# Output projection of a decoder layer as three products of rounded parts and rests

**Trace summary.** One profiled execution on the slowest core, in us unless ns is written; L12 is line 12 of the kernel. 1 busy time (PEld: TensorE's weight loads), 2 busy tenths in 40 slices (PEclk: granted clock), 3 DMA queues, 4 the chain that ended last, 5 costly groups with the idle time before them and its releaser, 6 DMA issues.

```text
span 1019.4 us, 13639 instructions
## 1 busy us (share of the span) xinstructions
PE 938.7 (92%) x4274; PEld 668.7 (66%) x4274; DVE 729.2 (72%) x1239; ACT 653.3 (64%) x842; POOL 601.0 (59%) x255
## 2 busy tenths in 40 slices
PE   6999699999998999999999899999999998999920
PEld 2666475545454777777777677777777776777720
DVE  0559957525846787878878778787878877778627
ACT  2354245622224788878888778888888886888721
POOL 1317052000003788878888658888887885688735
PEclk9999799999999899999999999999999999999965
DMA  9460003490162699999999999999999999899553
GB/s 350 178 213 27 0 1 135 169 380 30 42 247 81 230 377 358 360 357 359 366 364 368 359 349 372 350 372 361 356 356 365 363 363 360 324 352 372 150 148 131
DMA packets 52527, 275.01 MB, mean 270 GB/s; under 512 B 10472, under 2 KB 11240, under 8 KB 26640
## 3 DMA queue, kind: packets, MB, share of 16 engines
q1 hardware_dynamic: 34704, 232.86, 59.5%
q0 software_dynamic: 16048, 39.90, 15.5%
q10 hardware_dynamic: 1744, 1.86, 0.6%
HBM read 257.77 MB, written 33.57 MB: 286 GB/s over the span
## 4 chain that ended last, share of the span: by engine, by line
PE 81%; DVE 8%; DMA 6%; ACT 2%; issue 2%; POOL 1%; SPq 0%; ACTq 0%; POOLq 0%; DVEq 0%
PE bank L1435 73%; PE bank L1440 8%; DMA W<-in_w_e_up 4%; DVE sel L1075 2%; DVE top L1069 2%; DVE sh_acc L1419 1%; DMA rel<-in_rel_bias 1%; ACT w_hi L867 1%; DMA yr<-y_rows 1%; DMA y_rows<-y,idx_u 0%; DVE bn L1405 0%; DVE oh L1252 0%; DVE xgT_lo L1325 0%; DVE w_lo L1309 0%; DVE sh_acc L1402 0%
## 5 line engine op out<-in xcount | busy, mean ns | idle before, releaser
L1309 DVE TENSOR_TENSOR w_lo<-W,w_hi 128x2048 fp32r<-128x2048 f32 x128 | 296.2, 2319 | 113.4 <-ACT w_hi L867 113.2
L622 POOL TENSOR_TENSOR w_lo<-W,w_hi 128x1024 fp32r<-128x1024 f32 x64 | 218.1, 3408 | 112.0 <-ACT w_hi L922 112.0
L867 ACT ACTIVATE w_hi<-W 128x2048 fp32r<-128x2048 f32 x128 | 244.8, 1915 | 57.5 <-PE bank L1435 49.1
L1435 PE MATMUL bank<-w_hi,xgT_hi 128*96 128x512 f32 x512 | 209.1, 408 | 2.9 <-issue 1.7
L1435 PE MATMUL bank<-w_hi,xgT_lo 128*96 128x512 f32 x512 | 204.6, 400 | 0.0
L1435 PE MATMUL bank<-w_lo,xgT_hi 128*96 128x512 f32 x512 | 203.2, 397 | 0.0
L606 POOL DMA_INDIRECT y_rows<-y,idx_u x64 | 193.6, 3024 | 14.6 <-issue 9.1
L600 POOL DMA_INDIRECT xg<-x_rows,idx_u x64 | 110.9, 1733 | 23.6 <-issue 19.0
L922 ACT ACTIVATE w_hi<-W 128x2048 fp32r<-128x2048 f32 x64 | 122.3, 1911 | 0.0
L1435 PE MATMUL bank<-w_hi,hT_hi 128*128 128x512 f32 x256 | 106.1, 414 | 2.8 <-POOL w_lo L622 2.8
L1435 PEld LDWEIGHTS bank<-w_hi,xgT_hi 128*96 128x96 f32 x512 | 84.1, 164 | 36.9 <-issue 2.6
(11 more groups left out here) (219 smaller groups left out, 1323.8 us busy)
## 6 DMA issues: line engine op xcount, KB each, us to landing
W<-in_w_e_gate SPq DMA_DIRECT2D x64, 1024.0 KB, 10.6
W<-in_w_e_up SPq DMA_DIRECT2D x64, 1024.0 KB, 17.5
W<-in_w_e_down SPq DMA_DIRECT2D x64, 1024.0 KB, 11.8
w_chan<-in_w_chan SPq DMA_DIRECT2D x4, 1024.0 KB, 26.3
y_rows<-zeros POOLq DMA_DIRECT2D x8, 512.0 KB, 7.6
w_out_sb<-in_w_out SPq DMA_DIRECT2D x2, 2048.0 KB, 8.3
yr<-y_rows SPq DMA_DIRECT2D x8, 512.0 KB, 6.7
xT<-in_xT SPq DMA_DIRECT2D x4, 512.0 KB, 11.2
```

What stands on the lines that cost most here:

```text
L622: pool.tensor_tensor(Wd_lo[s][:, 1, :], Wd[s][:, 1, :], d_hi(n)[:, 1, :], ALU.subtract).then_inc(d_lo_p, 1)
L867: act.activation(gu_hi(n, j), half(Wgu[(n + 2) % SLOTS], j), ACT.Copy).then_inc(gu_his, 1)
L1309: dve.tensor_tensor(half(Wgu_lo[s], j), half(Wgu[s], j), gu_hi(n, j), ALU.subtract).then_inc(gu_los, 1)
L1435: return pe.matmul(dst, lhsT, rhs, start=start, stop=stop)
```

**Timings so far.**

| | before |
|---|---|
| median of three runs | 1021.38 us (1016.83 to 1022.94) |
| profiled execution, its own time | 1021.21 us |
| its span in the profile | 1019.4 us |
| granted TensorE clock, mean | 0.965 |
| TensorE (PE) busy | 938.7 us, 92% |
| VectorE (DVE) busy | 729.2 us, 72% |
| ScalarE (ACT) busy | 653.3 us, 64% |
| GpSimd (POOL) busy | 601.0 us, 59% |
| the chain that ended last | PE 81%, DVE 8%, DMA 6%, ACT 2% |
| output projection | first product at 206.2 us, last at 267.1 us |
| first product of the routed experts | 320.2 us |

**Task.**

```python
def hybrid_layer(x, mem, w_in, ...):
    ...
    y_a = dsa_attention(...)      # 8 heads, 512 columns
    y_b = short_conv(...)         # 256 columns
    y_c = memory_attention(...)   # 256 columns
    mix = jnp.concatenate([y_a, y_b, y_c], axis=-1) @ w_out      # 512x1024 by 1024x1024
    x = layer_norm(ALPHA * x + mix, ln1_g, ln1_b)
    ffn = moe_ffn(x, w_router, router_bias, w_e_gate, ...)       # 8 of 64 experts per token, and a shared one
    return layer_norm(ALPHA * x + ffn, ln2_g, ln2_b)
```

**Change tried.** Both operands of the output projection are split: the high part is the float32 value rounded to fp32r by ScalarE, the rest is the difference, taken by VectorE in place over the original. Each float32 product becomes three fp32r products: high by high, high by rest, rest by high. The rounded weights lie at 48 to 80 KB and the rounded mix at 80 to 96 KB, over the slots of experts 0 and 1, so these experts' loads move behind the last projection tile. Weight pieces 4 to 7 are rounded within the attention's units 3 to 6. The four tiles of blocks 0 and 1 are computed together, first all their products of pieces 4 to 7, then those of pieces 0 to 3, and block 0 is turned and its router logits computed behind all four.

```diff
 FILLS_V = (
-    + [("mo", 0, 0), ("mo", 0, 1)] + [f for b in range(1, TB) for f in (("mo", b, 0), ("x1T", b - 1, 1), ("mo", b, 1))]
+    + [("mo", 0, 0), ("mo", 0, 1), ("mo", 1, 0), ("mo", 1, 1), ("x1T", 0, 1)]
+    + [f for b in (2, 3) for f in (("mo", b, 0), ("x1T", b - 1, 1), ("mo", b, 1))]
...
+    w_out_lo = at("w_out_lo", 0, DK, D, dt=F32R)
+    w_out_hi = at("w_out_hi", 48, DK, D, dt=F32R)
+    mixT_hi = at("mixT_hi", 80, DK, T, dt=F32R)
+    mixT_lo = at("mixT_lo", 112, DK, T, dt=F32R)
...
+    def hi_place(k):
+        return (k - 4) % DK
...
     # SyncE
-        sp.wait_ge(s_filled, NO_S["ya", 3] + 1)
-        load_first(0)
-        load_first(1)
         for b in range(TB):
+            if b == TB - 1:
+                sp.wait_ge(v_filled, NO_V["mo", TB - 1, 1] + 1)
+                load_first(0)
+                load_first(1)
             sp.wait_ge(ln1, LN * (b + 1))
             sp.dma_start(x1_rows[:, b, :], X[:, b, :]).then_inc(x1_stored, 16)
...
     # ScalarE
+        def out_weights_rounded(k):
+            act.activation(w_out_hi[:, hi_place(k), :], w_out[:, k, :], ACT.Copy).then_inc(wo_his, 1)
+        def mix_rounded(k):
+            act.activation(mixT_hi[:, hi_place(k), :], mixT[:, k, :], ACT.Copy).then_inc(mix_his, 1)
         for i, (q, g) in enumerate(units):
             if i and i + 1 < len(units):
                 att_exps(i + 1)
+            if 3 <= i <= 6:
+                wait_dma(act, "w_out_high")
+                out_weights_rounded(i + 1)
...
+        for k in (4, 5, 6, 7):
+            mix_rounded(k)
         latent_out(*units[-1])
         for m in range(4):
+            bk = full_s(act, ("ya", m))
+            act.activation(mixT_hi[:, hi_place(m), :], bk[:, :], ACT.Copy).then_inc(mix_his, 1)
             empty(("ya", m), mixT[:, m, :])
+        wait_dma(act, "w_out_low")
+        for k in range(4):
+            out_weights_rounded(k)
...
     # VectorE
         wait_dma(dve, "x")
+        def mix_rest(n, k):
+            dve.wait_ge(mix_his, n + 1)
+            dve.tensor_tensor(mixT_lo[:, k, :], mixT[:, k, :], mixT_hi[:, hi_place(k), :], ALU.subtract).then_inc(mix_los, 1)
+        def out_weights_rest(n, k):
+            dve.wait_ge(wo_his, n + 1)
+            dve.tensor_tensor(w_out_lo[:, k, :], w_out[:, k, :], w_out_hi[:, hi_place(k), :], ALU.subtract).then_inc(wo_los, 1)
+        for n, k in enumerate((4, 5, 6, 7)):
+            out_weights_rest(n, k)
+        for n, k in enumerate((4, 5, 6, 7)):
+            mix_rest(n, k)
+        for m in range(4):
+            emptied_s(dve, ("ya", m))
+            mix_rest(4 + m, m)
+        for k in range(4):
+            out_weights_rest(4 + k, k)
...
         for b in range(TB):
             residual(b, 0)
-            if b:
+            if b >= 2:
                 x1_half(b - 1)
-            if b >= 2:
                 route(b - 2)
             residual(b, 1)
+            if b == 1:
+                x1_half(0)
             first_norm(b)
...
     # TensorE
+        def output_part(bk, b, j, first):
+            ks = (4, 5, 6, 7) if first else (0, 1, 2, 3)
+            cols, rows = slice(j * 512, (j + 1) * 512), slice(b * P, (b + 1) * P)
+            for k in ks:
+                if b == j == 0:
+                    done = ks.index(k) + 1 + (0 if first else 4)
+                    pe.wait_ge(mix_los, done)
+                    pe.wait_ge(wo_los, done)
+                mm(bk[:, :], mixT_hi[:, hi_place(k), rows], w_out_hi[:, hi_place(k), cols], first and k == 4, False)
+                mm(bk[:, :], mixT_hi[:, hi_place(k), rows], w_out_lo[:, k, cols], False, False)
+                last = mm(bk[:, :], mixT_lo[:, k, rows], w_out_hi[:, hi_place(k), cols], False, k == 3)
+            return last
         def output(b, j):
             bk = fill_v(pe, ("mo", b, j))
-            for n, k in enumerate((4, 5, 6, 7, 0, 1, 2, 3)):
-                if n == 4 and b == j == 0:
-                    wait_dma(pe, "w_out_low")
-                    emptied_s(pe, ("ya", 3))
-                last = mm(bk[:, :], mixT[:, k, b * P:(b + 1) * P], w_out[:, k, j * 512:(j + 1) * 512], n == 0, n == DK - 1)
-            last.then_inc(v_filled, 1)
+            output_part(bk, b, j, True)
+            output_part(bk, b, j, False).then_inc(v_filled, 1)
...
-        output(0, 0)
-        output(0, 1)
+        early = [(b, j, fill_v(pe, ("mo", b, j))) for b in range(2) for j in range(2)]
+        for b, j, bk in early:
+            output_part(bk, b, j, True)
+        for b, j, bk in early:
+            output_part(bk, b, j, False).then_inc(v_filled, 1)
         wait_dma(pe, "rt")
-        for b in range(1, TB):
+        x1_transposed(0)
+        router_logits(0)
+        for b in range(2, TB):
             output(b, 0)
             x1_transposed(b - 1)
             output(b, 1)
```

More of the change, by code:

```diff
@@ L263, in build @@
     ln1 = sem("ln1")
+    wo_his, wo_los = sem("wo_his"), sem("wo_los")
+    mix_his, mix_los = sem("mix_his"), sem("mix_los")
     root1 = sem("root1")
@@ L1625, in _ @@
             last.then_inc(s_filled, 1)
-        wait_dma(pe, "w_out_high")
         pe.wait_ge(conv, 2 * CONV)
         emptied_s(pe, ("yc", 1))
+        def output_part(bk, b, j, first):
[10 more added lines that the diff above has]
+            return last
         def output(b, j):
             bk = fill_v(pe, ("mo", b, j))
-            for n, k in enumerate((4, 5, 6, 7, 0, 1, 2, 3)):
-                if n == 4 and b == j == 0:
-                    wait_dma(pe, "w_out_low")
-                    emptied_s(pe, ("ya", 3))
-                last = mm(bk[:, :], mixT[:, k, b * P:(b + 1) * P], w_out[:, k, j * 512:(j + 1) * 512], n == 0, n == DK - 1)
-            last.then_inc(v_filled, 1)
+            output_part(bk, b, j, True)
+            output_part(bk, b, j, False).then_inc(v_filled, 1)
         def x1_transposed(b):
```

**Estimate beforehand.** TensorE was taken to set the time where the change acts. A saving of 10.4 us less charges of 3.2, 1, 1.4 and 1.5 us left about 3 us gained: 1018 us, range 1011 to 1024.

**Outcome.** Run time went down by 0.72%.

| | before | after |
|---|---|---|
| median time | 1020.45 us (16 executions, 1015.11 to 1023.88) | 1012.37 us (16 executions, 1008.43 to 1017.64) |
| ratio | | 0.9928, 95% interval 0.9909 to 0.9947 |
| profiled execution, its own time | 1021.21 us | 1009.54 us |
| its span | 1019.4 us | 1007.8 us |
| mean granted clock in it | 0.965 | 0.972 |

The kernel became 0.7% faster, 7.3 us by the ratio and 8.1 us by the medians. The two profiled executions differ by 11.6 us, more than the medians, so the pair of traces must not be read as if all its difference were the change's.

The account below looks back on a forecast made before the run.

Parts of the forecast that it names:

- The products' saving: Output projection on TensorE: 192 single-pass products take 44.5 us instead of 54.9 us for 128 passes, 10.4 us less.
- The late start: Projection's first product: waits for four weight rests and one mix rest on VectorE behind x, starting near 209.4, 3.2 us late.
- ScalarE's weight roundings in the attention: Attention, whose last units alternate between engines: ScalarE's roundings, half of 1.9 us each, fall into it; 1 us charged.
- VectorE's chain: Ahead of the projection: x lands at 203.8, then four weight rests at 1.22 us and one mix rest at about half.
- the 1 us: Attention: the charge for ScalarE's weight roundings falling into its last units, 1 us.
- a lower clock at the projection's start: Projection's first products: after a wait of several us, seven came 0.43 us apart in the profile; 1.4 us charged.
- a router product that no longer hides an evacuation: Behind the four outputs finished together: the first router product no longer hides VectorE's evacuation, 1.5 us more.
- The loads of experts 0 and 1: Expert weights: loaded some 55 us later, they still land before they are needed; no cost charged.
- The expert loop is unchanged and merely starts earlier: Routed experts: the loop itself stays the same and only begins sooner; no gain or cost of its own.
- The way to a slower end: Low clock for the first 48 products (9.5 us) while four roundings delay the attention (3.8 us): ends near 1028 us; slower by over 1%: 0.05.
- The prediction's sum: Whole kernel: 10.4 - 3.2 - 1 - 1.4 - 1.5, about 3 us gained.

**Why the prediction held its range, and which terms were off.**

The prediction was 1018 us with a range of 1011 to 1024 and 90% on a change within 1%. Measured were 1012.37 us against 1020.45, ratio 0.9928 (0.9909 to 0.9947), and 0.993 in a repeat. The range and the direction held; the size did not: about 3 us of gain were forecast and 7 measured.

**The main cause.** The projection is bound by TensorE, and three fp32r products are cheaper there than one float32 product. A float32 product of 512 columns took two passes of 0.43 us, 0.86 in all; an fp32r product took 0.228, three 0.684. Over 64 products that is 54.9 us against 43.8, 11.1 us less. With the float32 products put back into the changed kernel, its preparation, order and loads kept, the time rose to 1027.2 us, ratio 1.0054 to the kernel before, and the first product of the experts moved from 315.6 to 325.7 us. With the new order and the later expert loads alone, the ratio was 0.9997. So the products' pace brings the gain, and the rest of the change costs. The traces say the same when each is counted from the first evacuation into the mix: the experts' first product came after 158.6 us before, 159.6 with the order alone, 163.9 with the preparation too and float32 products, and 153.7 with the fp32r products.

The Trainium skill, in "FP8 and Floating Point Precision", TensorE Precision Notes, says that true FP32 takes four passes through the array, high and low parts each by each. The trace shows a float32 product as two records and not as four; if its 0.858 us are four such passes of 0.215, three of them make 0.64 us, as an estimate, and the three fp32r products took 0.684. The Trainium skill, in "TensorE: Matmul & The Clock Gate", Back-to-back issue gap, gives for 512 columns at the high clock about 216 ns as the isolated gap and about 131 ns for a sustained stream of weight loads and products. The 96 products here, each with a weight load of its own, came 228 ns apart at a granted clock of 1.00; the measured pace decides.

**What it gives back.** The first product came 4.65 us later (210.88 against 206.23 us), and from there to the shared expert the stage became 9.3 us shorter (53.7 against 63.0 us), so that 1.8 of the 11.1 us went into gaps between blocks. 9.3 - 4.65 leaves 4.65 us by which the experts started earlier (315.55 against 320.20). Counted from a common event ahead of the projection, the first evacuation into the mix, the experts' first product came after 158.6 us before, and after 153.7 and 153.6 us in two traces of the changed kernel: 5 us.

**The steps, one by one.**

- The products' saving was put at 10.4 us, from a pace of 0.232 in the expert loop. It measured 11.1 at 0.228. Right mechanism, a little undersized.
- The late start was put at 3.2 us for VectorE, which reaches the rests only after x has landed, plus 1 us for ScalarE's weight roundings in the attention. The total, 4.2, was close to the 4.65 measured. VectorE's chain was right: 5.8 us from the landing of x to the first product, where 5.6 were forecast. On top came a load of x that was issued 1.2 us later than before (192.62 against 191.41 us, 0.3 of it a shift between the traces), because it waits for attention work that a weight rounding had delayed. So the 1 us was about right in size, by a route that the prediction did not name. A second path ran beside it: without any rests the first product still came 2.4 us late, since TensorE itself left the attention late. Two of the four weight roundings made it wait 0.94 and 1.01 us longer there, and the mix roundings, which the prediction did not count, 0.30. VectorE's path ended 2.0 us after this one and hid it.
- 1.4 us were charged for a lower clock at the projection's start, after a row of the profile before in which seven products came 0.43 us apart. The prediction speaks of a wait of several us there; the row has 1.19. It did not happen here: the first 96 products ran at an even 0.228 us although TensorE had waited 1.91 us before them, and the granted clock was 1.00 from 206 to 265 us in all five profiles with this preparation. This term should have been a chance in the range, not a charge.
- 1.5 us for a router product that no longer hides an evacuation: gaps of 1.8 us in all. About right; with the new order alone the same stage grew by 1.1 us (64.1 against 63.0).
- The loads of experts 0 and 1, issued at 263.0 instead of 206.3 us, held nothing up: the first expert's product waited 1.19 us for the same VectorE operation before and after.
- "The expert loop is unchanged and merely starts earlier" held in the traces: from the first to the last such product 647.1 us before and 646.7 in a repeat of the change.
- The way to a slower end, a low clock over 48 products with all four roundings delaying the attention, was not met: the clock stayed up, and the roundings cost the attention 1.9 of the 3.8 us.

The prediction's sum was 3.3 us. With every term as measured it is 11.1 - 4.65 - 1.8, or 4.65 us: 0.7 more saved and 1.4 for a clock that did not fall, less 0.45 for the start and 0.3 for the gaps. **About 2 us of the measured 7 are left over**, and no step of the prediction names them. They go with the granted clock of the executions drawn: it averaged 0.9674 over 28 executions of the changed kernel and 0.9655 over 52 of the kernel before, and a straight line through the executions of all kernels, with a level for each kernel, gives 1.0 us for 0.001 of mean clock, so 1.9 us. That the clock is their cause is not shown by this line. Set to equal clock by it, the change is worth 6.4 us where the changed kernel was timed again, and 5.4 us where the first executions of the changed kernel are set against the 29 of the kernel before that were run next; the traces have 4.65 to 5.

That the clock comes from where the experts' start falls is not borne out, but not excluded either: with 20 superfluous products (4.5 us), so that the experts start where they did before, the changed kernel lost 4.8 us (by two ratios whose intervals are 2.4 and 1.9 us to either side), about the padding and not clearly the whole 7. Why the mean clock was 0.002 higher stays open; in single profiles the lower-clock stretches at the first experts come and go with the same kernel (a clock of 1.00 from 300 to 345 us in one profile of the changed kernel, 0.92 in another). The Trainium skill, in "TensorE: Matmul & The Clock Gate", The HAM clock gate, calls the number of slow matmuls run-variable because the monitor runs freely. The two profiles of one kernel agree that it varies; the reason no run here shows.

**What to carry to other kernels.**

Where TensorE is the bound and its products are float32, set what three fp32r products take against one float32 product: splitting both operands into a rounded part and a rest paid 0.17 us for each 512-column product here (0.858 - 0.684), and the splitting must fit where the other engines idle. Look at every engine that prepares, and at what stands behind the new instruction in its list: two weight roundings of 1.04 us, each ahead of an evacuation that TensorE needed, cost it 1.9 us, while four mix roundings of 2.18 us together at another place cost it 0.30. Delays on two paths to one product are not to be added: the later path sets its start, and a delay early enough, as of the load of x here, can sit on both. Two profiles of single executions differed by 11.6 us where the change was worth 7; count a stage's shift from a common event, and take the total from many executions.

**What the runs showed of the hardware.**

After a wait of 1.91 us TensorE's products of the projection ran at the full pace of 0.228 us from the second on, at a granted clock of 1.00. Behind a wait of 1.19 us in the profile before, ahead of the first expert, seven came 0.43 us apart, at a granted clock of 0.50 (the lower level, 1.2 GHz). The same wait of 1.19 us stands ahead of the first expert in all eight profiles: in four of them the products behind it ran at full pace, in four the clock fell within the first three, and the changed kernel is on both sides. The length of the last wait does not tell which happens.

ScalarE rounds 128 x 1024 elements to fp32r in 1.04 to 1.13 us, and copies as many as float32 in the same 1.04 to 1.13 us: the rounding itself costs no more than the copy.
